# A two-block transformer in one launch: softmax weights of half of block 1's heads applied token-major and divided after the weighing, norms read from PSUM, deviations by logarithm and exponential

**Profile.** How to read it: one execution, slowest core, us unless ns; L and a number is a source line. 1 busy time by engine, 2 the same in 40 slices (tenths; PEclk the granted TensorE clock), 3 DMA queues, 4 the chain that set the end, 5 groups by cost and what they waited for, 6 DMA issues and landing times.

```text
span 1890.6 us, 24703 instructions
## 1 busy us (share of the span) xinstructions
PE 1870.0 (99%) x9720; PEld 1585.6 (84%) x9720; DVE 1218.7 (64%) x1789; ACT 1084.6 (57%) x1569; POOL 42.0 (2%) x63
## 2 busy tenths in 40 slices
PE   8999999999999999999999999999999999999999
PEld 7879998879999888888888788888888888888887
DVE  6868777676777645557876654565455688665544
ACT  7866555776555644468855544354435886545442
POOL 2000000000000000000010100000000002000000
PEclk9999999999999999999999999999999999999999
DMA  8535565545556455455555655555554446455553
GB/s 250 187 112 186 171 205 174 178 136 178 191 188 198 160 176 200 168 179 166 175 193 201 193 185 201 178 187 178 192 195 171 161 163 222 156 192 177 178 200 111
DMA packets 157773, 340.92 MB, mean 180 GB/s; under 512 B 6182, under 2 KB 19083, under 8 KB 157147
## 3 DMA queue, kind: packets, MB, share of 16 engines
q1 hardware_dynamic: 154400, 327.24, 50.6%
q0 software_dynamic: 2800, 11.91, 2.1%
q10 hardware_dynamic: 459, 0.20, 0.0%
HBM read 338.24 MB, written 1.09 MB: 179 GB/s over the span
## 4 chain that ended last, share of the span: by engine, by line
PE 86%; DVE 6%; ACT 5%; issue 2%; DMA 1%; DVEq 0%; ACTq 0%; SPq 0%
PE bank L478 27%; PE bank L480 27%; PE bank L479 27%; DVE w_lo L2048 2%; ACT w_hi L1295 1%; PE bank L562 1%; PE bank L527 1%; DVE qk L2241 1%; PE bank L788 1%; PE bank L811 1%; PE bank L832 1%; DMA raw<-in_ffn_w_gate 1%; PE bank L876 1%; ACT tmp L1554 0%; PE bank L1062 0%
## 5 line engine op out<-in xcount | busy, mean ns | idle before, releaser
L2048 DVE TENSOR_TENSOR w_lo<-raw,w_hi 128x1024 fp32r<-128x1024 f32 x620 | 735.7, 1225 | 165.8 <-ACT w_hi L1295 158.8
L1295 ACT ACTIVATE w_hi<-raw 128x1024 fp32r<-128x1024 f32 x620 | 629.3, 1053 | 264.5 <-PE bank L480 182.7
L478 PE MATMUL bank<-w_hi,r_hi 128*128 128x512 f32 x1344 | 533.1, 397 | 1.7 <-DVE r_lo L2072 1.1
L480 PE MATMUL bank<-w_hi,r_lo 128*128 128x512 f32 x1344 | 524.2, 390 | 0.0
L479 PE MATMUL bank<-w_lo,r_hi 128*128 128x512 f32 x1344 | 523.4, 389 | 0.0
L478 PEld LDWEIGHTS bank<-w_hi,r_hi 128*128 128x128 f32 x1344 | 252.4, 188 | 56.7 <-DVE r_lo L2072 3.3
L480 PEld LDWEIGHTS bank<-w_hi,r_lo 128*128 128x128 f32 x1344 | 252.2, 188 | 53.8
L479 PEld LDWEIGHTS bank<-w_lo,r_hi 128*128 128x128 f32 x1344 | 252.7, 188 | 49.7
L478 PE MATMUL bank<-w_hi,z_hi 128*128 128x512 f32 x656 | 259.5, 396 | 0.7 <-DVE z_lo L2048 0.7
L480 PE MATMUL bank<-w_hi,z_lo 128*128 128x512 f32 x656 | 256.0, 390 | 0.0
L479 PE MATMUL bank<-w_lo,z_hi 128*128 128x512 f32 x656 | 255.5, 390 | 0.0
(11 more groups left out here) (222 smaller groups left out, 1606.3 us busy)
## 6 DMA issues: line engine op xcount, KB each, us to landing
raw<-in_w_in SPq DMA_DIRECT2D x79, 1024.0 KB, 5.1
raw<-in_ffn_w_down SPq DMA_DIRECT2D x44, 1024.0 KB, 5.0
raw<-in_w_up SPq DMA_DIRECT2D x40, 1024.0 KB, 5.3
raw<-in_ffn_w_gate SPq DMA_DIRECT2D x40, 1024.0 KB, 5.3
raw<-in_ffn_w_up SPq DMA_DIRECT2D x40, 1024.0 KB, 5.5
raw<-in_w_down SPq DMA_DIRECT2D x22, 1024.0 KB, 4.9
raw<-in_w_out SPq DMA_DIRECT2D x16, 1024.0 KB, 5.1
raw<-in_w_o_rnn SPq DMA_DIRECT2D x8, 1024.0 KB, 5.1
```

What stands on the lines that cost most here:

```text
L478: pe.matmul(out_, lh, rh, start=start, stop=False, skip_group_check=True)
L480: return pe.matmul(out_, ll, rh, start=False, stop=stop, skip_group_check=True)
L1295: A_(w_hi[:, n % NH, :], raw[:, u % NS, HALF * h:HALF * (h + 1)], ACT.Copy).then_inc(hi_ready, 1)
L2048: return V.tensor_tensor(dst, src, hi.bitcast(F32), ALU.subtract)
```

**Timings so far.**

| | before |
|---|---|
| median of 3 runs | 1891.48 us (1891.2 to 1891.88) |
| the profiled execution, its span | 1890.6 us |
| TensorE (PE) busy | 1870.0 us, 99% |
| VectorE (DVE) busy | 1218.7 us, 64% |
| ScalarE (ACT) busy | 1084.6 us, 57% |
| DMA | 340.92 MB, mean 180 GB/s |
| the chain that ended last | PE 86%, DVE 6%, ACT 5%, issue 2% |
| mean granted TensorE clock | 0.999 |

**Reference program.**

```python
def first_block(...):
    for i in range(DEPTH):                       # 2 layers
        h = rms_norm(x, ln_attn_g[i])
        dq, dk, dv, mq, mk, mv = jnp.split(h @ w_in[i], cuts, axis=-1)   # six chunks of 512
        # each of dq, dk, mq, mk is normed over groups of 64
        y_diff = diff_attention(...)   # 4 heads, two softmax maps each: a = p0 - lam * p1, then a @ v (128 wide),
                                       # rms_norm over 128, times (1 - lam_init)
        y_moba = moba_attention(...)   # 8 heads of 64; at 256 tokens plain causal softmax with a relative bias
        x = x + jnp.concatenate([y_diff, y_moba], axis=-1) @ w_out[i]
        x = x + conv_ffn(rms_norm(x, ln_ffn_g[i]), ...)
```

**Modification.** Only block 1's attention changes, in both layers.

- Pairs 4 to 7: the weights are turned undivided, straight after the exponentials. The weighing takes the turned weights as the stationary operand and 64 columns of `v` as the moving one, so the result is token-major; VectorE multiplies it by the reciprocal sums while it reads PSUM (`scale_heads`), TensorE turns it with two more transposes (`turn_heads`), and it is split from there. `probs_t` has two buffers.
- Pairs 0 to 3: the two maps are combined in one step (`combine`) with the factor -lambda * sum0 / sum1, and the missing 1/sum0 is applied to the weighed result.
- Norms: ScalarE squares directly from PSUM (`squares_of`), VectorE scales directly from PSUM; the copy to `staged` by ScalarE is gone. The root is exp(-0.5 * ln(...)), with one table set loaded ahead.
- The lists of TensorE, ScalarE and VectorE are ordered anew, banks are assigned anew, and the first matmuls of `out_part(2, 0)` wait for one tile of the attention's result at a time.

```diff
             def turn(where, p):
 
                 no = pair_at(where, p)
-                pe.wait_ge(probs_ready, no + 1)
-                if p:
+                if where[0] == 1 and p >= 4:
+                    pe.wait_ge(exp_ready, no + 1)
+                else:
+                    pe.wait_ge(probs_ready, probs_at(where, p) + 1)
...
-                    if where[0] == 1:
-                        o, c0, n = bank[E][64 * m:64 * m + 64, :], 512 + (2 * (p - 4) + m) * 64, 64
...
+            def weigh_heads(where, p):
+
+                pe.wait_ge(pt_ready, pair_at(where, p) + 1)
+                pe.wait_ge(v_ready, 4 * where[1] + 4)
+                if p > 4:
+                    pe.wait_ge(ym_ready, att_at(where, p))
+                pt = probs_t[p % 2]
+                for m in range(2):
+                    c0 = 512 + (2 * (p - 4) + m) * 64
+                    o0, o1 = (bank[B][:, t * P + 64 * m:t * P + 64 * m + 64] for t in range(TB))
+                    pe.matmul(o0, pt[:, m, 0:128], v[:, 0, c0:c0 + 64], start=True, stop=True, skip_group_check=True)
+                    pe.matmul(o1, pt[:, m, 128:256], v[:, 0, c0:c0 + 64], start=True, stop=False,
+                              skip_group_check=True)
+                    mm = pe.matmul(o1, pt[:, m, 256:384], v[:, 1, c0:c0 + 64], start=False, stop=True,
+                                   skip_group_check=True)
+                mm.then_inc(pv_done, 1)
+
+            def turn_heads(where, p):
+
+                pe.wait_ge(ym_ready, att_at(where, p) + 1)
+                if p > 4:
+                    pe.wait_ge(att_out, att_at(where, p))
+                for t in range(TB):
+                    mm = pe.transpose(bank[B + 1][:, t * P:(t + 1) * P], staged(1)[:, t, P * (p - 4):P * (p - 3)], ident)
+                mm.then_inc(turned_y, 1)
...
                 part(4, 3)
+                turn(where, 2)
                 part(5, 0)
-                part(5, 1)
-                turn(where, 2)
+                turn(where, 3)
                 scores(where, 4)
-                turn(where, 3)
-                part(5, 2)
                 weigh_diff(where)
                 scores(where, 5)
+                part(5, 1)
+                part(5, 2)
+                scores(where, 6)
                 turn(where, 4)
+                turn_diff(where)
                 part(5, 3)
-                scores(where, 6)
-                turn_diff(where)
-                weigh(where, 4)
+                out_part(0, 0)
+                turn(where, 5)
+                weigh_heads(where, 4)
                 scores(where, 7)
-                turn(where, 5)
-                weigh(where, 5)
-                out_part(0, 0)
+                turn_heads(where, 4)
+                weigh_heads(where, 5)
                 turn(where, 6)
                 out_part(0, 1)
-                weigh(where, 6)
+                weigh_heads(where, 6)
+                turn_heads(where, 5)
+                turn(where, 7)
                 out_part(1, 0)
-                turn(where, 7)
+                weigh_heads(where, 7)
+                turn_heads(where, 6)
                 out_part(1, 1)
-                weigh(where, 7)
+                turn_heads(where, 7)
                 out_part(2, 0)
...
+            def group_rstd(count, hd, at):
+
+                act.wait_ge(gss_ready, at + 1)
+                A_(gstd[:, 0:count], gss[:, 0:count], ACT.Ln, bias=eps[:, :], scale=1.0 / hd).then_inc(log_ready, 1)
+                act.wait_ge(log_ready, at + 1)
+                A_(gstd[:, 0:count], gstd[:, 0:count], ACT.Exp, scale=-0.5).then_inc(gstd_ready, 1)
...
-                    A_(staged(i)[:, t, :], bank[(A, B)[i % 2] + t][:, :], ACT.Identity, scale=rstd[:, t:t + 1]
-                       ).then_inc(q_staged, 1)
...
+                    A_(sq[:, t, :], bank[(A, B)[i % 2] + t][:, :], ACT.Square, scale=rstd[:, t:t + 1]
+                       ).then_inc(sq_ready, 1)
...
+            def combine(where, p):
+                l, e = where[1], p % 2
+                dve.wait_ge(exp_ready, pair_at(where, p) + 1)
+                own.link(V.reciprocal(hrec[:, p, :], hsum[:, p, :]))
+                own.wait()
+                first_, second = (src[:, p, :].rearrange("p (t m) -> p m t", m=2)[:, m, :]
+                                  for m, src in ((0, hsum), (1, hrec)))
+                own.link(V.scalar_tensor_tensor(out=esc[:, e, 0:2], in0=first_, scalar=neglam[:, l:l + 1], in1=second,
+                                                op0=ALU.mult, op1=ALU.mult))
+                own.wait()
+                for t, cs in ((1, slice(0, 256)), (0, slice(256, 384))):
+                    last = V.scalar_tensor_tensor(out=probs[:, e, 0, cs], in0=probs[:, e, 1, cs],
+                                                  scalar=esc[:, e, t:t + 1], in1=probs[:, e, 0, cs],
+                                                  op0=ALU.mult, op1=ALU.add)
+                last.then_inc(probs_ready, 1)
...
+            def scale_heads(where, p):
+
+                dve.wait_ge(pv_done, att_at(where, p) + 1)
+                if p == 4:
+                    dve.wait_ge(turned_q, 8 * where[1] + 8)
+                V.tensor_tensor(staged(1)[:, :, P * (p - 4):P * (p - 3)].rearrange("p t (m d) -> p t m d", m=2),
+                                bank[B][:, 0:SEQ].rearrange("p (t m d) -> p t m d", t=TB, m=2),
+                                hrec[:, p, :].rearrange("p (t m) -> p t m", t=TB).unsqueeze(3)
+                                .broadcast_to([P, TB, 2, HD1]), ALU.mult).then_inc(ym_ready, 1)
```

More of the change, by code:

```diff
@@ L168, in build_program @@
         probs_d = tmp[:, 1536:3072].rearrange("p (n k) -> p n k", n=4)
-        probs_t = tmp[:, 1536:2304].rearrange("p (m k) -> p m k", m=2)
+        probs_t = [tmp[:, 1536 + 768 * n:2304 + 768 * n].rearrange("p (m k) -> p m k", m=2) for n in range(2)]
         decay = [d.rearrange("p (m k) -> p m k", m=2) for d in (
@@ L289, in att_at, with probs_at @@
             return 4 * layer + p - 4 if block == 1 else 4 * LAYERS + 4 * layer + p
+        def probs_at(where, p):
+            return 4 * where[1] + p if where[0] == 1 else 4 * LAYERS + 4 * where[1] + p
         def x_banks(where, n):
-            return (C, C + 1, E, E + 1) if (where[0] == 1 and n == 1) or where == (1, 0) and n == 0 else (B, B + 1, C, C + 1)
+            if where[0] == 1 and n == 1:
+                return (B, B + 1, E, E + 1)
+            return (C, C + 1, E, E + 1) if where == (1, 0) and n == 0 else (B, B + 1, C, C + 1)
         def x_tile(where, n, k):
@@ L483, in nothing, with quarter @@
                 pass
-            def quarter(u, half, n, banks, oh, ol, ready=None, free=None):
+            def quarter(u, half, n, banks, oh, ol, ready=None, free=None, each=None):
                 def tile(t, kk):
@@ L507, in quarter @@
                     for kk in range(4):
+                        if each is not None:
+                            each(kk)
                         mm = tile(0, kk)
@@ L819, in turn @@
                 no = pair_at(where, p)
-                pe.wait_ge(probs_ready, no + 1)
-                if p:
+                if where[0] == 1 and p >= 4:
+                    pe.wait_ge(exp_ready, no + 1)
+                else:
+                    pe.wait_ge(probs_ready, probs_at(where, p) + 1)
+                if where[0] == 1 and p < 4:
+                    if p >= 2:
+                        pe.wait_ge(pt_ready, no - 1)
+                elif p:
                     pe.wait_ge(pt_ready, no)
-                if (where[0] == 1 and p > 4) or (where[0] == 2 and p):
+                if where[0] == 2 and p:
                     pe.wait_ge(att_out, att_at(where, p - 1) + 1)
@@ L827, in turn @@
                     pe.wait_ge(qk_ready, 8 * LAYERS + 16 * where[1] + 16)
-                maps = 1 if where[0] == 1 and p < 4 else 2
-                for m in range(maps):
+                maps = (E + p % 2,) if where[0] == 1 and p < 4 else (E, E + 1)
+                for m, b in enumerate(maps):
                     e = probs[:, p % 2, m, :]
                     for c, at in ((0, 256), (1, 0), (2, 128)):
-                        mm = pe.transpose(bank[E + m][:, 128 * c:128 * c + 128], e[:, at:at + 128], ident)
+                        mm = pe.transpose(bank[b][:, 128 * c:128 * c + 128], e[:, at:at + 128], ident)
                 mm.then_inc(turned_p, 1)
@@ L853, in turn_diff @@
             def turn_diff(where):
-                pe.wait_ge(dn_ready, where[1] + 1)
+                pe.wait_ge(dn_ready, 2 * where[1] + 2)
                 src = staged(0)
@@ L905, in y_tiles, with y_tile @@
                         pe.wait_ge(dn_out, 2 * l + 2)
[L906 to L909, removed]
+                        if n == 1:
+                            pe.wait_ge(logits_ready, pair_at(where, 7) + 1)
+                    def y_tile(kk):
+                        pe.wait_ge(att_out, att_at(where, 4 + kk) + 1)
```

(113 more changed lines are left out.)

158 lines of the change are left out of this document (73 added, 85 removed).

**Effect.** Change in run time: -0.3%.

| | before | after |
|---|---|---|
| median | 1891.48 us (1891.2 to 1891.88) | 1885.61 us (1885.14 to 1887.46) |
| ratio of after to before | | 0.997, 95% interval 0.996 to 0.9981 |
| the profiled execution, its span | 1890.6 us | 1883.3 us |
| TensorE busy | 1870.0 us | 1871.3 us |
| VectorE, ScalarE busy | 1218.7, 1084.6 us | 1207.7, 1061.0 us |

The change made the kernel 5.9 us (0.3%) faster. The two profiled executions differ by 7.3 us: that of after is its fastest, and that of before had a longer span than most of its runs.

What follows compares the result with a forecast made beforehand. The prediction took TensorE, busy for 1870.0 of 1890.6 us, to bound the kernel. Its terms, -7.6 - 0.8 + 2 + 4 = -2.4, with part of the clock's loss back about -3 us, gave 1888.5 us, range 1884.5 to 1893.0.

Steps and rivals of the forecast that it cites:

- The step on the waits: Block 1's attention: four TensorE waits, once in each layer, add up to 7.6 us, plus some 0.1 us more at each.
- The step on new waits: Block 1's attention: the new order leaves or creates about 1 us of TensorE waiting in each layer, +2 us in the sum.
- The step on added work: Weighing of pairs 4 to 7: more products and two added transposes cost TensorE about +0.5 us per pair, +4 us in all.
- The step on the clock: Layer 1's attention: granted clock was 0.91 in the stretch of the waits; closing them may return about 1 us more.
- The way to the other side: Block 1's attention: 64-column matmuls bound at 0.13 us by weight loads, 2 us wait per layer on pair 3's exponentials; about 1894 us.

**Why the prediction was right in direction and half in size.**

**The main cause.** The kernel is faster because four waits of TensorE in block 1's attention, 3.78 us in each layer, are gone entirely, and with them, in most runs, a fall of TensorE's granted clock. The largest of the other terms is the added work, which takes 5.4 us back. TensorE was busy for 99% of the time on both sides, so only the stretches in which it stood still, and its own work, could count. The 23.6 us of busy time taken from ScalarE and the 11.0 us taken from VectorE moved the end only as far as they closed those waits. Which part closed which wait is known in part only. The finer wait ahead of the third output chunk closes one of the four by itself (0.95 us in each layer, with it alone added to the kernel before). With the division and the square root both put back into the changed kernel, 0.77 us of waiting in each layer came back. The rest goes with the order of the lists, the buffers, the norms read from PSUM and the combined differential maps together; no run tells these apart.

**The step on the waits held.** The prediction put 7.6 us, and some 0.8 us of slow starts behind the waits, as all that could be won there. The traces show 7.56 us of waits gone. Around each of them the matmul ahead took 0.07 us longer than its like without a wait behind it, and the first one after it up to 0.04 longer, in all some 0.8 us, as forecast. A new order gives more than its waits, though: projections in layer 0 are shorter by 0.54 us, mainly as fewer of their matmuls are followed by one with 64 stationary rows or columns.

**The step on new waits failed.** It set +2 us for waits that the new order would leave or create, since the third turning and the weighing of the differential heads come one and two quarters of a projection earlier and the new turning of pair 4's result has one set of scores ahead of it. The third turning in fact comes two quarters earlier, and still the trace has no wait there. The chains had been shortened by more than the order asked: with the division put back ahead of the turning the attention grew by only 0.27 and 0.73 us, with the square root and its table loads put back by 0.02 and 0.17, and with both by 1.32 and 1.39 us, with a wait of 0.77 us in each layer. The prediction counted the quarters of a projection that no longer cover a chain, but did not sum the durations that had left the chain as well. On the table loads the Trainium skill, page "ScalarE: Activation LUTs", section "Table sets: the hidden batching unit", says that going between exponential and root loads a table each way while one set holds both the logarithm and the exponential. The traces agree: the kernel before loads a table (1.28 us) at each root of the attention and at the exponential or logarithm after it, the kernel after loads none there.

**The step on added work was right in kind and somewhat small.** It forecast +0.25 us for the products and +0.25 for the two transposes of a pair, 4 us in all. Measured are +0.48 and +0.20, 5.4 us in all. The mis-sized term is the 64-column matmul: estimated at about 0.09 us, it took 0.109 on average and 0.112 in a row of them, which is what a 128-column one of the same kind takes in the same trace (0.112). That halving the moving columns saved nothing is the chief cost of the token-major form. The price is real: leaving out a third of these products made layer 0 shorter by 1.76 us, the full distance of the sixteen matmuls. In layer 1 the same cut won 0.07 us, as a wait of 1.67 us opened.

**The step on the clock was too small.** The prediction returned about half a microsecond of it in the sum. In the trace of before, layer 1's attention was 1.43 us longer than layer 0's with the same waits, and the granted clock was 0.66 in the five microseconds after the first three of them. A mean clock of 0.999 or less stood in 27 of 34 runs of the kernel before and in 2 of 40 of kernels with the new lists; the mean is of the whole execution, so where the clock fell is known only for the trace. The seven runs of before with the full mean clock had a median of 1890.2 us, the others 1891.8. The kernel before with only the finer wait ahead of the third output chunk (1889.96 us) kept three of the four waits, and its mean clock was below 1 in 9 of 11 runs. So the fall goes with the gaps, though not in each execution, and what decides it from run to run is not shown. The Trainium skill, page "TensorE: Matmul & The Clock Gate", section "What's actually happening", tells of a clock gate between the 2.4 GHz source and the array that is set by how busy the engine has been lately; the order of events here, gaps first and the lower clock behind them, agrees.

**One term was missing.** Block 2's attention, which the change does not touch, lost a wait of 1.2 us. A division by VectorE there took 2.47 us before and 1.01 after; in the first case operations of GpSimd ran beside it, in the second they fell elsewhere. When the changed kernel with a third of the new products left out reached this place with GpSimd beside it again, the division took 2.45 us and TensorE waited 1.1 us; with the finer wait alone added to the kernel before, and in the changed kernel with the old channel-major weighing, it took 2.03 and 2.04 us with GpSimd beside it, and TensorE waited 0.6 us. This is a collision by timing, not a merit of the change. The Trainium skill, page "SBUF — State Buffer", section "SBUF: two separate sides", explains such cases: VectorE in some of its forms and GpSimd take one shared pair of ports in turn, and the loser stands still; the durations above agree, but no run here tells apart which operand takes the pair.

**The sum again.** Forecast: -7.6 - 0.8 + 2 + 4 - 0.6 = -3. Shown in the profiled attentions: -7.56 for waits, +5.4 for added work, -1.4 for the clock, and -1.2 for the slow starts and the small rest, -4.8. Block 2 adds -1.3 in this pair of traces, and a start that took 4.33 us in one execution and 3.19 in the other adds -1.15; the medians, which even out the start, differ by -5.9. How much of block 2's part stands in the medians was not isolated. The runs of before with the full mean clock lie 4.6 us above the median of the changed kernel, and the attentions without their clock term give 3.4; the 1.2 us between them are as much as block 2's part, which speaks for it but does not show it. So the forecast missed by 2.9 us with misses of both signs: 2 us of waits that never came, 0.8 of the clock and 1.3 in block 2 on one side, 1.4 of added work on the other. Without the dearer work the time would have been about 1884.2 us, below the stated range; that it lies inside owes something to luck.

**The way to the other side did not come.** It wanted weight loads to hold 64-column matmuls at 0.13 us and a wait of 2 us in each layer on pair 3's exponentials. The matmuls took 0.11, halfway from the estimate of 0.09 to that price, and that wait never appeared.

**Is the token-major weighing needed?** No run says so. With the new order and the old channel-major weighing (divided ahead of the turning) the kernel took 1885.7 us, the same as with the token-major one. Its first attention was 1.7 us shorter. Its second was 0.7 us longer, with a wait of 2.41 us: ScalarE's copy of the last head's result stands in its list behind the rounding of a weight that TensorE does not need yet, and this weight landed at 421 us whether it was asked for at 412 or at 415. Behind the attention this kernel needed 1.6 us more, 0.57 of them for a wait in block 2's attention. In layer 1 the changed kernel is thus already close to a limit, and work taken from TensorE there turns into a wait. The limit is one of the order as much as of the DMA: no run puts the copy ahead of that rounding, so what the channel-major weighing could give is open.

**What to carry to other kernels.**

Where one engine is busy for 99%, add up its waits by name before anything else: they, with some 0.1 us more at each, are most of what a better order can give, and any work that the change adds to that engine is paid at the distance from one matmul to the next, not at the instruction's duration, as long as nothing else binds. When a chain is both moved earlier and made shorter, sum both in microseconds; two shortenings of one chain may each look useless when undone alone. After such a change look for the next limit in the same place before taking more work from the busy engine; here it was a copy that stands in its engine's list behind work on a weight that lands late.

**What the runs showed of the hardware.**

- A 64-column float32 product against 128 stationary columns cost as much as a 128-column one: 0.109 to 0.112 us from one matmul to the next. The old form, with 64 stationary columns, streamed 256 and 128 columns in 0.121 and 0.086 us on average (layer 0).
- A 512-column matmul had 0.23 us to the next of its kind, and 0.32 us to a following one with 64 stationary rows or columns.
- Four in-place multiplications of VectorE on 128 partitions took 1.01 us alone and from 2.03 to 2.47 us with GpSimd's additions beside them.
- The same twenty warm-up matmuls at the start took from 3.19 to 4.48 us in eight traces, so that two executions can differ by over a microsecond through the start alone.
- The granted clock fell for a few microseconds after gaps that leave TensorE busy for 3.0 of 5 us, in layer 1 of one trace (0.66 in the next five) and not in another with nearly the same gaps (1.00).
